# Block kernel on one core: the factors of two norms applied after the linear products

## What was changed

The factor row is no longer multiplied into the norm's input. x is split with the gain alone as each chunk arrives, and the product K, V and queries are multiplied by the row behind the product; the second norm's input is likewise split with the gain while the output product still runs, into W, and the row is multiplied in at the relu. The row itself is made by one product with a matrix of ones for each half, a root of 128 x 512 and a reciprocal of 128 x 512 in SBUF. VectorE now takes the relu. x is loaded in eight pieces instead of four, behind the constants' vector and the weight tile of K. Buffers move: RX takes a third raw weight slot until the queries are done, and the MLP's buffers and W change places. The modulation reductions stand between relu and square.

```diff
         slot_last, place_last, count = {}, {}, {}
         for t, x in enumerate(tiles):
-            x.slot = t % N_RAW if t < first_ring else ring[(t - first_ring) % len(ring)]
+            x.slot = t % few if t < n_few else t % N_RAW if t < first_ring else ring[(t - first_ring) % len(ring)]
             x.place = t % few if t < n_few else (t - n_few) % N_HL
             x.raw_before, x.place_before = slot_last.get(x.slot), place_last.get(x.place)
             x.load = count[x.slot] = count.get(x.slot, 0) + 1
...
+    class NormRow(NormH):
+        def __init__(self, name, sg, n, sq, row, **other):
+            super().__init__(name, sg, n, sq, None, **other)
+            while self.b_sums[1] != self.b_sums[0] + 1:
+                self.b_sums = (self.b_sums[1], next_banks())
+            self.b, self.row_of = self.b_sums[0], row
+        def plan_end(self):
+            for steps, x in ((self.s.pe, "sum"), (self.s.act, "sd"), (self.s.dve, "inv")):
+                steps.plan(*[(self.name, x, i) for i in range(2)])
+        def sums(self, pe, i):
+            claim(pe, self.b + i)
+            pe.wait_ge(*self.s.dve(self.name, "add", self.n - 1, i))
+            pe.e.matmul(bank(self.b + i), ones[:], self.sq[0][:, half(i)], start=True, stop=True).then_inc(
+                *self.s.pe.one(self.name, "sum", i))
+            hand_over(self.b + i, 1, self.s.act(self.name, "sd", i))
+        def root(self, act, i):
+            act.wait_ge(*self.s.pe(self.name, "sum", i))
+            act.e.activation(self.row_of[:, half(i)], bank(self.b + i), ACT.Sqrt, bias=EPSV,
+                             scale=1.0 / (128 * self.n)).then_inc(*self.s.act.one(self.name, "sd", i))
+        def inverse(self, dve, i):
+            dve.wait_ge(*self.s.act(self.name, "sd", i))
+            dve.e.reciprocal(self.row_of[:, half(i)], self.row_of[:, half(i)]).then_inc(
+                *self.s.dve.one(self.name, "inv", i))
 
...
     dg = at("dg", [8, P], O_V + 56 * KB)
     tmp = [at(f"tmp{i}", [1024], O_V + 4 * i * KB) for i in range(2)]
...
     vz = pair("vz", [8, 192], O_V + 32 * KB, O_V + 38 * KB)
-    R = [at(f"R{i}", [1024], O_X + (16 + 4 * i) * KB) for i in range(2)]
...
-    si = Stage(sem, "in")
-    nm1 = NormH("n1", si, 8, sq, INV1024, warm=120)
-    nm1.plan_banks()
-    for k in range(8):
...
+    si.dve.plan(("k", 0), ("k", 1), ("v", 0), ("v", 1))
     T_K = tile("w_k", 0, si.pe("k"))
     T_V = tile("w_v", 0, si.pe("v"))
 
     def in_sp(sp):
-        for i in range(4):
-            sp.e.dma_start(X[:, 2 * i:2 * i + 2, :], A["xT"][:, 2 * i:2 * i + 2, :]).then_inc(x_in[i].sem, 16)
+        sp.e.dma_start(vec[:], A["vec"]).then_inc(vec_in.sem, 16)
+        load_tile(sp, T_K)
+        for k in range(8):
+            sp.e.dma_start(X[:, k, :], A["xT"][:, k, :]).then_inc(x_in[k].sem, 16)
+            if k == 0:
+                load_tile(sp, T_V)
 
     def in_pool(pool):
-        for dst, src in ((ident, "ident"), (ones, "ones"), (vec, "vec"), (gq, "gq"), (gk, "gk"), (rope, "rope")):
+        for dst, src in ((ident, "ident"), (ones, "ones"), (gq, "gq"), (gk, "gk"), (rope, "rope")):
             pool.e.dma_start(dst[:], A[src]).then_inc(consts.sem, 16)
-        u1.on_pool(pool)
 
     def in_act(act):
-        for k in range(7):
-            nm1.square(act, k, X[:, k, :], x_in[k // 2].at(1))
+        make_hi(act, T_K)
+        act.wait_ge(*vec_in.at(1))
+        for k in range(8):
+            if k == 1:
+                make_hi(act, T_V)
+            elif k > 1:
+                nm1.square(act, k - 2, X[:, k - 2, :])
+            act.wait_ge(*x_in[k].at(1))
+            act.e.activation(U[0][:, k, :], X[:, k, :], ACT.Copy, scale=G1[:, k:k + 1]).then_inc(*si.act.one("uh", k))
+        nm1.square(act, 6, X[:, 6, :])
         for i in range(2):
             nm1.square_half(act, i, X[:, 7, :])
-        act.wait_ge(*consts.at(6))
         nm1.warm(act)
-        make_hi(act, T_V)
         for i in range(2):
             nm1.root(act, i)
-        u1.on_act(act)
+        make_hi(act, T_V + 1)
 
     def in_dve(dve):
-        for k in range(1, 7):
-            nm1.add(dve, k)
+        make_lo(dve, T_K)
+        dve.wait_ge(*vec_in.at(1))
+        for k in range(8):
+            if k == 1:
+                make_lo(dve, T_V)
+            dve.wait_ge(*si.act("uh", k))
+            dve.e.scalar_tensor_tensor(U[1][:, k, :], X[:, k, :], G1[:, k:k + 1], f(U[0][:, k, :]), ALU.mult,
+                                       ALU.subtract).then_inc(*si.dve.one("ul", k))
+            if k > 1:
+                nm1.add(dve, k - 1)
         for i in range(2):
             nm1.add_half(dve, i)
-        make_lo(dve, T_V)
-        dve.wait_ge(*consts.at(6))
-        nm1.diag(dve, dg, 0)
-        u1.on_dve(dve, dg, lambda k: [x_in[k // 2].at(1)])
+        nm1.inverse(dve, 0)
+        make_lo(dve, T_V + 1)
+        nm1.inverse(dve, 1)
         for i in range(2):
             dve.wait_ge(*si.pe("k"))
-            dve.e.tensor_scalar(R[0][:, half(i)], bank(kv_b[i]), 0.125, None, ALU.mult).then_inc(*si.dve.one("k", i))
+            dve.wait_ge(*si.dve("n1", "inv", i))
+            dve.e.scalar_tensor_tensor(R[0][:, half(i)], bank(kv_b[i]), 0.125, RX[:, half(i)], ALU.mult,
+                                       ALU.mult).then_inc(*si.dve.one("k", i))
+        for i in range(2):
+            dve.wait_ge(*si.pe("v"))
+            dve.e.tensor_tensor(R[1][:, half(i)], bank(kv_b[2 + i]), RX[:, half(i)], ALU.mult).then_inc(
+                *si.dve.one("v", i))
 
     def in_pe(pe):
-        pe.wait_ge(*consts.at(6))
-        for i in range(2):
-            nm1.sums(pe, i)
-        nm1.rows(pe, dg)
-        hand_over(nm1.b, 2, si.dve("u", "t", 7))
         wk, wv = use(pe, T_K), use(pe, T_V)
         for b in kv_b:
             claim(pe, b)
         for k in range(8):
-            pe.wait_ge(*u1.done(k))
+            if k == 7:
+                pe.wait_ge(*consts.at(5))
+                for i in range(2):
+                    nm1.sums(pe, i)
+            pe.wait_ge(*si.dve("ul", k))
             for i in range(2):
                 mk = mm3(pe.e, bank(kv_b[i]), cols(wk, k, 128), ch(U, k, 512 * i, 512 * i + 512), k == 0, k == 7)
             if k == 7:
...
+    qr = at("qr", [2, 8, 2, 256], O_X)[:, :, 0, :, 0:128]
     Ohi, Olo = pair("O", [1024], O_HL + 16 * KB, O_HL + 20 * KB)
...
         tiles[T_Q[j]].done = sw.pe("q", j, 1)
+    w_raw_free[2] = [sw.dve("qr", 7, 1)]
...
     def swa_act(act):
         def queries(j, i):
-            act.wait_ge(*sw.pe("q", j, i))
+            act.wait_ge(*sw.dve("qr", j, i))
             if j > 1:
                 act.wait_ge(*sw.pe("logits", j - 2, 3))
-            else:
-                act.wait_ge(*u1.done(7))
-                act.wait_ge(*u1.done(6))
             for h in range(2):
-                act.e.activation(qst[j % 2][h][rows_of(h), half(i)], bank(B_Q[i])[rows_of(h), :],
+                act.e.activation(by_block2(qst[j % 2][h][rows_of(h), half(i)]), qr[rows_of(h)],
                                  ACT.Copy).then_inc(*sw.act.one("q", j, i, h))
 
...
             act.e.activation(kst[h][0][rows_of(1 - h), :], f(kst[h][0][rows_of(h), :]),
                              ACT.Copy).then_inc(*sw.act.one("k2", h))
-        for i in range(2):
-            act.wait_ge(*si.pe("v"))
...
     def swa_dve(dve):
+        def by_row(j, i):
+            dve.wait_ge(*sw.pe("q", j, i))
+            if j or i:
+                dve.wait_ge(*sw.dve("q", *((j, 0) if i else (j - 1, 1)), 1))
+            dve.e.tensor_tensor(qr, by_block2(bank(B_Q[i])), by_block2(RX[:, half(i)]), ALU.mult).then_inc(
+                *sw.dve.one("qr", j, i))
         def queries(j, i):
             for h in range(2):
                 dve.wait_ge(*sw.act("q", j, i, h))
-                dve.e.tensor_tensor(qst[j % 2][h][rows_of(1 - h), half(i)], bank(B_Q[i])[rows_of(h), :],
-                                    f(qst[j % 2][h][rows_of(h), half(i)]),
+                dve.e.tensor_tensor(by_block2(qst[j % 2][h][rows_of(1 - h), half(i)]), qr[rows_of(h)],
+                                    f(by_block2(qst[j % 2][h][rows_of(h), half(i)])),
                                     ALU.subtract).then_inc(*sw.dve.one("q", j, i, h))
 
...
@@ -972,7 +917,7 @@
         queries(0, 0, range(8))
         for i in range(2):
             claim(pe, B_T[i])
-            pe.wait_ge(*sw.act("v", i))
+            pe.wait_ge(*si.dve("v", i))
             for n in range(4):
                 m = pe.e.transpose(bank(B_T[i], n * P, n * P + P),
                                    R[1][:, 512 * i + n * P:512 * i + n * P + P], ident[:])
...
@@ -1006,7 +951,7 @@
                     if s == 3:
                         pe.wait_ge(*sw.act("row", j, 0))
                     elif j < 7:
-                        pe.wait_ge(*sw.dve("q", j + 1, 1, 1))
+                        pe.wait_ge(*sw.dve("qr", j + 1, 1))
                     for n in range(4):
```

(178 more changed lines are left out.)

18 lines of the change are left out of this document (5 added, 13 removed).

## What the kernel has to compute

```python
def rms_norm(x, g):
    xf = x.astype(jnp.float32)
    y = xf * lax.rsqrt(jnp.mean(xf * xf, axis=-1, keepdims=True) + RMS_EPS)
    return (y * g.astype(jnp.float32)).astype(x.dtype)

u = rms_norm(h, attn_norm[i])
mix = swa_mixer(u, swa_w_qkv[j], swa_sinks[j], swa_w_o[j])   # qkv = u @ w_qkv, windowed attention
h = h + mix
h = h + squared_relu_mlp(rms_norm(h, mlp_norm[i]), mlp_w_up[i], mlp_w_down[i])
...
```

## Baseline

| what | value |
|---|---|
| time, median of 3 runs | 2341.78 us (2336.95 to 2341.79) |
| time of the profiled execution | 2334.64 us |
| its span | 2332.8 us |
| mean granted TensorE clock | 0.978 |
| busy PE, PEld, DVE, ACT, POOL | 95%, 79%, 61%, 44%, 10% |

### Its profile

One profiled execution on the slowest core, in us unless ns is written; L12 is line 12 of the kernel. 1 busy time (PEld: TensorE's weight loads), 2 busy tenths in 40 slices (PEclk: granted clock), 3 DMA queues, 4 the chain that ended last, 5 costly groups with the idle time before them and its releaser, 6 DMA issues.

```text
span 2332.8 us, 27732 instructions
## 1 busy us (share of the span) xinstructions
PE 2218.5 (95%) x11250; PEld 1853.6 (79%) x11250; DVE 1411.8 (61%) x2253; ACT 1014.9 (44%) x1594; POOL 236.6 (10%) x325
## 2 busy tenths in 40 slices
PE   5999899999999999999999999999999998499997
PEld 4899787888888888887888898788887885378886
DVE  5667534544544545557623228277887745789997
ACT  4677513221121121234422225366666324378785
POOL 2110101010110110100000004000000100111211
PEclk9999999999999999999999999999999999799998
DMA  3122611332432433423122112000001612899996
GB/s 142 48 73 64 244 46 37 95 100 89 137 100 90 136 99 101 136 86 84 55 77 88 39 46 82 32 1 1 1 1 42 252 55 104 347 325 387 386 382 204
DMA packets 79184, 280.64 MB, mean 120 GB/s; under 512 B 9872, under 2 KB 10032, under 8 KB 77392
## 3 DMA queue, kind: packets, MB, share of 16 engines
q1 hardware_dynamic: 48240, 172.77, 20.8%
q0 software_dynamic: 29664, 101.90, 13.9%
q10 hardware_dynamic: 1152, 4.19, 0.4%
HBM read 243.17 MB, written 35.66 MB: 120 GB/s over the span
## 4 chain that ended last, share of the span: by engine, by line
PE 84%; DVE 8%; ACT 4%; DMA 2%; issue 1%; POOLq 0%; SPq 0%; POOL 0%; ACTq 0%; DVEq 0%
PE psum L98 25%; PE psum L99 25%; PE psum L100 25%; PE psum L2490 2%; PE psum L2501 2%; ACT MP_hi L2591 1%; PE psum L1024 1%; ACT PB L2557 1%; DVE MP_lo L2684 1%; DVE small L2637 1%; PE psum L997 1%; DVE w_lo L242 1%; DMA gal<-gas 1%; PE psum L3278 1%; PE psum L3051 1%
## 5 line engine op out<-in xcount | busy, mean ns | idle before, releaser
L98 PE MATMUL psum<-U_hi,w_hi 128*128 128x512 f32 x1200 | 471.3, 393 | 7.5 <-DVE U_lo L503 3.7
L99 PE MATMUL psum<-U_lo,w_hi 128*128 128x512 f32 x1200 | 469.4, 391 | 0.0
L100 PE MATMUL psum<-U_hi,w_lo 128*128 128x512 f32 x1200 | 469.2, 391 | 0.0
L233 ACT ACTIVATE w_hi<-raw 128x1024 fp32r<-128x1024 f32 (+2 forms) x163 | 162.6, 1003 | 305.4 <-PE psum L100 296.7
L98 PEld LDWEIGHTS psum<-U_hi,w_hi 128*128 128x128 f32 x1200 | 226.9, 189 | 58.2 <-issue 9.9
L100 PEld LDWEIGHTS psum<-U_hi,w_lo 128*128 128x128 f32 x1200 | 226.4, 189 | 48.1
L99 PEld LDWEIGHTS psum<-U_lo,w_hi 128*128 128x128 f32 x1200 | 226.8, 189 | 44.9
L242 DVE TENSOR_TENSOR w_lo<-raw,w_hi 128x1024 fp32r<-128x1024 f32 (+2 forms) x162 | 187.5, 1166 | 101.2 <-ACT w_hi L233 100.9
L98 PE MATMUL psum<-a_hi,w_hi 128*128 128x512 f32 x512 | 199.2, 389 | 0.0
L99 PE MATMUL psum<-a_lo,w_hi 128*128 128x512 f32 x512 | 199.2, 389 | 0.0
L100 PE MATMUL psum<-a_hi,w_lo 128*128 128x512 f32 x512 | 199.2, 389 | 0.0
(11 more groups left out here) (420 smaller groups left out, 4610.8 us busy)
## 6 DMA issues: line engine op xcount, KB each, us to landing
rawe<-in_w_e SPq DMA_DIRECT2D x112, 512.0 KB, 15.6
mraw<-in_w_mod POOLq DMA_DIRECT2D x128, 256.0 KB, 2.9
rawx<-in_w_e SPq DMA_DIRECT2D x56, 512.0 KB, 16.1
raw<-in_w_up SPq DMA_DIRECT2D x32, 512.0 KB, 3.6
raw<-in_w_dn SPq DMA_DIRECT2D x32, 512.0 KB, 3.6
raw<-in_w_e SPq DMA_DIRECT2D x24, 512.0 KB, 16.0
X<-in_xT SPq DMA_DIRECT2D x4, 1024.0 KB, 9.3
raw<-in_w_q SPq DMA_DIRECT2D x8, 512.0 KB, 4.4
```

What stands on the lines that cost most here:

```text
L98: e.matmul(o, l[0], r[0], start=first, stop=False, skip_group_check=skip)
L99: e.matmul(o, l[0], r[1], start=False, stop=False, skip_group_check=skip)
L100: return e.matmul(o, l[1], r[0], start=False, stop=last, skip_group_check=skip)
L233: act.e.activation(hi, src, ACT.Copy).then_inc(w_hi, 1)
```

## On the chip

New time over old: 0.9955, so close to no change.

| | kernel before | changed kernel |
|---|---|---|
| median | 2340.01 us (2336.95 to 2344.09, 6 runs) | 2328.80 us (2326.84 to 2330.12, 6 runs) |
| ratio | | 0.9955, 95% interval 0.9944 to 0.9965 |
| span of the profiled execution | 2332.8 us | 2326.7 us |
| mean granted TensorE clock | 0.978 | 0.977 |

The change makes the kernel 11.2 us faster, with an interval of 8.2 to 13.1 us. Some 23 us had been forecast.

A forecast was written before the change was run, and what follows sets the result against it. The prediction took TensorE to bound the kernel where the change acts, except in two gaps waiting for a norm. Its sum was 2341.8 - 15 - 9 + 1 = 2318.8, forecast as 2319 us, range 2310 to 2331.

The forecast's parts named there:

- The step for the start: Up to the first logits: products from about 10 us, end near 36, less 4 us for reciprocals; 15 us gained.
- The step for the second norm's gap: Behind the output product: the 9 us gap and some 2 us slow clock go, less 2 for sums; 9 us gained.
- the charge of 1 us for VectorE's added work in the attention and the MLP: 16 row products and 64 relus of 0.7 us each go to VectorE, mostly hidden; 1 us lost.
- The stated danger: VectorE's order sets the pace; 11 us of row products and 45 of relus fall on the path; about 2375 us; slower 0.04.

## Looking back

### Why the prediction was right in its direction and held in its range, and missed half of its gain

The forecast was 2319 us, in a range of 2310 to 2331, against 2341.8 for the kernel before. The changed kernel took 2328.8, and the kernel before 2340.0 over six runs. The gain is 11.2 us (8.2 to 13.1) and not 23. The time lies in the range by its width, and not because the terms of the sum all held.

**The main cause of the gain is the first norm's part: with it alone the kernel took 2330.3 us, ratio 0.9957, where the whole change gives 0.9955.** TensorE no longer waits for the norm of x. The first products of K and V start at 10.5 us instead of 29.75, since x is split with the gain alone as its chunks land and the factor row is multiplied in behind the products. In the kernel before, ScalarE waited for a piece of x for the last time at 12.35 us; from then to 29.75 it was the norm's chain and not the loading of x that held TensorE:

```profile
12.35 2.01 ACT L279 ACTIVATE sq<-X 128x1024 f32<-128x1024 f32 x2 [1.25 <-DMA X<-in_xT]
```

**The main cause of the missing half is one wait in the MLP.** TensorE stands for 6.74 us before its fifth up tile and then runs slowly; with only the order of the weight splits changed so that this wait goes, the kernel took 2318.95 us.

**The step for the start was right.** It foresaw products from 10 us on, their end near 36 and 15 us won up to the first logits; they started at 10.5 and ended at 35.9, and the logits came 15.3 us earlier in this trace (13.9 and 14.1 in two other traces with the same first part). A reciprocal of 128 x 512 was estimated at 4 us, from bounds of 0.7 and 8.1, and two of them together were to take 4 us off the lead. One takes 3.35 us. Both stand before K can be scaled:

```profile
33.06 3.35 DVE L433 RECIPROCAL RX<-RX 128x512 f32<-128x512 f32 x1 [4.13 <-ACT RX L428]
...
36.33 1.16 DVE L242 TENSOR_TENSOR w_lo<-raw,w_hi 128x1024 fp32r<-128x1024 f32 x1
37.41 3.34 DVE L433 RECIPROCAL RX<-RX 128x512 f32<-128x512 f32 x1
40.67 1.22 DVE L516 SCALAR_TENSOR_TENSOR R<-psum,RX 128x512 f32<-128x512 f32 x2
```

With a product by a constant (0.43 us) in their place the logits came 3.1 us earlier, and 3.4 us of it were there at the MLP's end. The Trainium skill, "VectorE: DVE Perf Modes", section "First, the fixed hardware budget", says that reciprocal runs as an iterative divide in hardware. No run here shows how it is built; 3.35 us against 0.43 for a product of the same shape is in keeping with it.

**The step for the second norm's gap was right.** It claimed 9 us; 8.1 were won between the last sum behind the output product and the first relu. Its small terms, 2 us of slow clock that go and 2 us for the new sums, about cancel as it had them: from the first up product to the first relu both kernels take the same, 34.85 us (367.60 to 402.45) and 34.69 (349.61 to 384.30). The new reciprocals, 6.57 us together, lie behind the up products and cost nothing there.

**The step that failed is the charge of 1 us for VectorE's added work in the attention and the MLP.** It weighed load, busy time against the stretch, and both stretches did have room: at steady state TensorE issued 443 matmuls in 100 us of the MLP before and after, with VectorE at 51.0 and 57.0 us. What it left out of the sum was the order behind the first relus. The first three up tiles end together, so that six half tiles are to be split in a row, and the two weight splits that feed the fifth up tile (the high part on ScalarE, the low part on VectorE) stand behind all six in both engines' queues. In the kernel before ScalarE took the relu and the square of one half while VectorE worked on the other: the six took 8.0 us (402.45 to 410.44), and the fifth tile's low part was ready at about 413.1 us, where its first product started at 413.18, in step behind the fourth tile's last at 412.90. It was just in time. With the relu on VectorE each half is a chain of VectorE, ScalarE, VectorE, VectorE, and none overlaps the next:

```profile
387.03 0.68 DVE L1241 SCALAR_TENSOR_TENSOR relu<-psum,R 128x512 f32<-128x512 f32 x1
387.74 0.63 ACT L1211 ACTIVATE a_hi<-relu 128x512 fp32r<-128x512 f32 x1 [2.09 <-DVE relu L1241]
388.41 0.69 DVE L1246 TENSOR_TENSOR relu<-relu 128x512 f32<-128x512 f32 x1 [0.70 <-ACT a_hi L1211]
389.13 0.69 DVE L1248 TENSOR_TENSOR a_lo<-relu,a_hi 128x512 fp32r<-128x512 f32 x1
389.74 0.68 DVE L1241 SCALAR_TENSOR_TENSOR relu<-psum,R 128x512 f32<-128x512 f32 x1
```

One half takes 2.71 us (387.03 to 389.74), and the weight splits begin 14.8 us after the first relu (384.30 to 399.14) instead of 8.0. TensorE waits 6.74 us, and then runs at the lower level:

```profile
400.00:404.00 4.00, 2.13 (x5) 0.50 0.21 61
404.00:408.00 4.00, 4.00 (x13) 0.69 0.93 325
408.00:412.00 4.00, 4.00 (x19) 1.00 0.20 26
```

In these windows (TensorE's busy us and matmuls, then its granted clock) it is granted 0.50, 1.2 GHz, just behind the wait, 0.69 over the next four microseconds and 1.00, 2.4 GHz, from 408 us on. Between 401.87 and 408.00 us 17 products start, and 17 take 3.8 us at the 0.226 us each of the steady stretch (443 in 100 us); so the slow clock costs some 2.3 us, an estimate from these rows, and with the wait that is the 9.0 us lost between the first relu and the MLP's end. The kernel with a product in place of the first norm's reciprocals has the same second part, and its trace repeats this: a wait of 6.74 us, 0.53 and 0.61 behind it, and 635.9 us from the first relu to the first store, where the changed kernel takes 635.8 and the kernel before 626.8. The Trainium skill, "TensorE: Matmul & The Clock Gate", section "What's actually happening", puts it that "the default state is throttled, and activity releases the throttle"; the trace agrees, with 0.50 behind the idle stretch and 1.00 again after work.

That it is order and not load was shown on the chip: with the splits of the fifth and sixth up tile put between the relus of the first three, and nothing else changed, the wait was gone, TensorE had 134 matmuls instead of 93 between 390 and 420 us, and the kernel took 2318.95 us, ratio 0.9913. That is a gain of 20.7 us on the 2339.7 of the kernel before in those runs, of 23 forecast. That the time itself meets the forecast's 2319 is in part luck: the forecast set out from 2341.8, and the attention took more than it had.

**The attention cost more than the forecast had, too.** The lead of 15.3 us at the first logits is 12.4 at the first round's row of inverse sums. Windows between these two marks, in the kernel before, the changed kernel and the one with a product in place of the first norm's reciprocals (busy us and instructions of TensorE, its weight loads, VectorE, ScalarE and GpSimd; then the granted clock, the DMA share and GB/s):

```profile
67.60:86.80 19.20, 19.20 (x112) 16.74 (x111) 12.65 (x55) 15.14 (x44) 0.55 (x1) 1.00 0.22 66
...
52.30:74.40 22.10, 20.90 (x110) 17.86 (x111) 16.78 (x60) 15.67 (x44) 0.55 (x1) 0.92 0.21 61
...
49.20:70.90 21.70, 19.58 (x111) 16.68 (x111) 16.75 (x61) 15.60 (x45) 0.55 (x1) 1.00 0.21 62
```

The changed kernel loses 2.9 us here: a wait of 1.20 us for the second query tile's low part, which stands behind the chain of K's and the first query's splits on VectorE, and 1.7 us of busy time more, at a granted clock of 0.86 and 0.71 in the windows from 52 to 60 us, where the kernel before has 1.00 at the same place (68 to 76 us). The third kernel keeps 1.00 and loses 2.5 us all the same, 2.1 of them in waits. In the two other traces with the reciprocals and the same first part it is 3.7 and 3.6 us, with clocks down to 0.50. The 16 row products of 0.69 us cost nothing in the steady rounds: four rounds, between the loads of the bias, take 101.35 us in both kernels (109.09 to 210.44, and 96.90 to 198.25). Another 1.8 us of the lead goes between the last row of inverse sums and the end of the output product, where the granted clock is 0.50 from 248 to 252 us. The kernel with the cheap product loses 2.0 us there, with 0.50 from 244 to 248 us. The two other traces lose nothing there and stay at 1.00 from 236 us on; their lead at the output product's end, 10.3 and 10.4 us, is about that of the changed kernel (10.1) all the same, as it was smaller before. Every trace of the case has one slow stretch some 15 to 20 us ahead of the last row (down to between 0.59 and 0.74); why two of them have a second one stays open.

**The stated danger came in kind, but small and elsewhere.** It had VectorE's order, not its load, set the pace, with all relus and row products held up behind the modulation's loads, and 2375 us. The order did set the pace once, in a burst at the MLP's entry and without the modulation's loads, for 9.0 us; in the steady stretches TensorE stayed full. So the mechanism that failed the sum was named beside it, but for another place.

What stays open: the split of the loss at the fifth up tile between the wait (6.74 us) and the slow clock (some 2.3) is read from two traces, and no run had the one without the other. The first norm's part also loads x in smaller pieces and K's weights ahead of it, and no run parts this from the moved factor row. Nor does a run part the two halves of the second norm's change, the relu on VectorE and the input that is split early.

### What to carry to other kernels

When an operation moves to another engine, price two things: the engine's busy share over the steady stretch, and the serial chain at each stage's entry, where several results become due at once and the feed of the next tile queues behind them. Look for what was just in time before: here a weight split was ready within 0.1 us of its first product, and six half tiles at 2.7 us each in place of 1.3 were enough to give back a whole gap of 8 us. The remedy took no work away: the weight splits were queued between the half tiles, and 9.9 us more were won. Moving a factor behind a linear product takes the norm off TensorE's path, but its wide reciprocal stays on the path of the first consumer that needs the scaled result.

### What the runs showed of the hardware

A reciprocal of 128 x 512 float32 on VectorE took 3.35 us in SBUF, against 0.43 us for a product with a constant of the same shape and 0.69 us for a product of two operands. A wait of 6.7 us of TensorE was followed by a granted clock of 0.50, in two traces, so that it cost some 9 us and not 6.7.
